# Moving the causal mask of stick-breaking attention from GpSimd and the scan into TensorE's scores

**Trace summary.** How to read it: one execution, slowest core, us unless ns; L and a number is a source line. 1 busy time by engine, 2 the same in 40 slices (tenths; PEclk the granted TensorE clock), 3 DMA queues, 4 the chain that set the end, 5 groups by cost and what they waited for, 6 DMA issues and landing times.

```text
span 768.2 us, 9526 instructions
## 1 busy us (share of the span) xinstructions
PE 710.5 (92%) x3371; PEld 589.8 (77%) x3371; DVE 532.8 (69%) x598; ACT 417.3 (54%) x447; POOL 88.1 (11%) x122
## 2 busy tenths in 40 slices
PE   4999999999999999999469999999999999968894
PEld 3888888888888888887148888888888888856783
DVE  4849486453365435745738999999999999966625
ACT  6482933452344442113218787777787877852713
POOL 2040411110111132001010010000000000004101
PEclk9999999999999999999759999999999999999998
DMA  8831314223123374402927899999999999887002
GB/s 244 263 115 56 110 55 147 87 96 110 56 90 118 108 285 139 140 25 89 417 96 277 345 421 411 403 415 413 412 418 418 408 421 405 324 303 270 3 1 110
DMA packets 55882, 173.32 MB, mean 226 GB/s; under 512 B 6792, under 2 KB 25768, under 8 KB 43432
## 3 DMA queue, kind: packets, MB, share of 16 engines
q1 hardware_dynamic: 46040, 146.13, 49.6%
q10 hardware_dynamic: 6352, 14.16, 5.0%
q0 software_dynamic: 3456, 12.58, 4.6%
HBM read 156.08 MB, written 16.78 MB: 225 GB/s over the span
## 4 chain that ended last, share of the span: by engine, by line
PE 82%; DVE 8%; ACT 3%; DMA 3%; issue 3%; POOL 1%; SPq 0%; POOLq 0%; DVEq 0%; ACTq 0%
PE bank L1569 25%; PE bank L1571 25%; PE bank L1570 24%; PE bank L1766 2%; DMA raw<-in_w_in_dram 1%; PE bank L1678 1%; PE bank L1800 1%; ACT whi L857 1%; PE bank L1732 1%; PE bank L1666 1%; DMA yg<-expert_out_scratch,slot_i 1%; PE bank L1667 1%; PE bank L1668 1%; DVE xc L1226 1%; DMA X<-h_scratch,idx_now 1%
## 5 line engine op out<-in xcount | busy, mean ns | idle before, releaser
L1155 DVE TENSOR_TENSOR wlo<-raw,whi 128x2048 fp32r<-128x2048 f32 x127 | 290.3, 2296 | 81.1 <-ACT whi L857 72.1
L857 ACT ACTIVATE whi<-raw 128x2048 fp32r<-128x2048 f32 x127 | 244.3, 1925 | 92.0 <-PE bank L1571 88.5
L1569 PE MATMUL bank<-hT_hi,whi 128*128 128x512 f32 x256 | 102.6, 401 | 4.1 <-DVE hT_lo L1179 4.1
L1569 PE MATMUL bank<-whi,XT_hi 128*128 128x512 f32 x256 | 103.5, 404 | 1.5 <-DVE XT_lo L1450 1.5
L1571 PE MATMUL bank<-hT_hi,wlo 128*128 128x512 f32 x256 | 101.2, 395 | 0.0
L1570 PE MATMUL bank<-hT_lo,whi 128*128 128x512 f32 x256 | 100.9, 394 | 0.0
L1571 PE MATMUL bank<-whi,XT_lo 128*128 128x512 f32 x256 | 100.8, 394 | 0.0
L1570 PE MATMUL bank<-wlo,XT_hi 128*128 128x512 f32 x256 | 100.5, 393 | 0.0
L1569 PEld LDWEIGHTS bank<-hT_hi,whi 128*128 128x128 f32 x256 | 48.9, 191 | 15.1 <-issue 4.3
L1569 PEld LDWEIGHTS bank<-whi,XT_hi 128*128 128x128 f32 x256 | 48.9, 191 | 11.4 <-DVE XT_lo L1450 1.9
L1571 PEld LDWEIGHTS bank<-hT_hi,wlo 128*128 128x128 f32 x256 | 48.8, 190 | 10.6
(11 more groups left out here) (255 smaller groups left out, 1227.5 us busy)
## 6 DMA issues: line engine op xcount, KB each, us to landing
raw<-in_w_exp_gate_dram SPq DMA_DIRECT2D x32, 1024.0 KB, 10.3
raw<-in_w_exp_up_dram SPq DMA_DIRECT2D x32, 1024.0 KB, 8.7
raw<-in_w_exp_down_dram SPq DMA_DIRECT2D x32, 1024.0 KB, 9.7
raw<-in_w_in_dram SPq DMA_DIRECT2D x18, 1024.0 KB, 5.2
expert_out_scratch<-Y SPq DMA_DIRECT2D x16, 512.0 KB, 5.8
gates_scratch<-stage ACTq DMA_DIRECT2D x16, 256.0 KB, 2.0
raw<-in_w_out_dram SPq DMA_DIRECT2D x4, 1024.0 KB, 5.1
raw<-in_w_ple_gate_dram SPq DMA_DIRECT2D x4, 1024.0 KB, 12.4
```

The source lines that it names most:

```text
L857: act.activation(whi[c % SPLIT_SLOTS][:], raw[raw_slot[c]][:], copy).then_inc(hi_ready, 1)
L1155: dve.tensor_tensor(wlo[c % SPLIT_SLOTS][:], raw[raw_slot[c]][:], whi[c % SPLIT_SLOTS][:].bitcast(F32), ALU.subtract).then_inc(lo_ready, 1)
L1569: pe.matmul(dst, lhs[0], rhs[0], start=first, stop=False)
```

**Starting point.**

| | before |
|---|---|
| median of 3 runs | 769.98 us (769.95 to 771.8) |
| profiled execution | 769.95 us, span 768.2 us |
| TensorE matmuls busy | 710.5 us (92%) |
| VectorE busy | 532.8 us (69%) |
| ScalarE busy | 417.3 us (54%) |
| GpSimd busy | 88.1 us (11%) |
| chain that ended last, share of TensorE | 82% |
| granted clock of TensorE, mean | 0.97 |

**Task.**

```python
def one_block(args):
    q_blk, start = args
    z = jnp.einsum('bhqd,bhkd->bhqk', q_blk, k).astype(jnp.float32) * scale
    q_pos = start + jnp.arange(Q_BLOCK)
    causal = key_pos[None, :] < q_pos[:, None]
    log_not = jnp.where(causal, jax.nn.log_sigmoid(-z), 0.0)
    suffix = lax.cumsum(log_not, axis=3, reverse=True) - log_not
    w = jnp.where(causal, jnp.exp(jax.nn.log_sigmoid(z) + suffix), 0.0)
    return jnp.einsum('bhqk,bhkd->bhqd', w.astype(v.dtype), v)
```

**Change tried.** For the block on the diagonal, a matmul adds a constant matrix to the scores in PSUM: `hidden`, which is 0 where the key is before the query and -1e30 elsewhere, times the identity. Then sigmoid gives beta = 0 and rest = 1 there. GpSimd's masks, the tile `unseen` and the semaphore `beta_masked` go away, and the scan multiplies by a column of ones in place of the maximum. The matmul contracts over 128 partitions; those of the scores around it contract over the 64 of one head. Two constants, `hidden` and a float32r identity, are made by VectorE at the start.

```diff
         ident = small("ident", [P, P])
+        ident_r = small("ident_r", [P, P], F32R)
...
-        unseen = small("unseen", [P, HALF])
+        hidden = small("hidden", [P, P], F32R)
...
-            step(pool.memset(unseen[:], 0.0))
-            step(pool.affine_select(out=unseen[:, HALF - P:], in_=unseen[:, HALF - P:], compare_op=ALU.is_gt,
-                                    fill=1.0, base=0, pattern=[[-1, P]], channel_multiplier=1))
...
-                elif job[0] == "z":
-
-                    for b in range(3):
-                        wait_read(pool, ("z", job[1], b))
-                        for i, _ in Z_IN[b]:
-                            d = beta[:, z_at[i] + P * i:z_at[i] + P * i + P]
-                            pool.affine_select(out=d, in_=d, compare_op=ALU.is_gt, fill=0.0, base=0,
-                                               pattern=[[-1, P]], channel_multiplier=1).then_inc(beta_masked, 1)
...
             dve.wait_ge(consts_made, 1)
+            dve.tensor_copy(ident_r[:], ident[:]).then_inc(consts_cast, 1)
             dve.tensor_copy(before_b[:].bitcast(BF16), before[:]).then_inc(consts_cast, 1)
             dve.tensor_copy(ones_b[:].bitcast(BF16), ones[:]).then_inc(consts_cast, 1)
+
+            dve.tensor_scalar(hidden[:], before[:], BIG, BIG, ALU.mult, ALU.subtract).then_inc(consts_cast, 1)
...
                             dve.tensor_tensor_scan(left[:, left_at[i]:left_at[i] + w][:, ::-1],
                                                    rest[:, z_at[i]:z_at[i] + w][:, ::-1],
-                                                   unseen[:, HALF - w:][:, ::-1], 1.0,
-                                                   ALU.mult, ALU.max).then_inc(left_ready, 1)
+                                                   ones[:, 0:1].broadcast_to([P, w]), 1.0,
+                                                   ALU.mult, ALU.mult).then_inc(left_ready, 1)
...
                             dve.wait_ge(left_ready, T * h + n)
-                            dve.wait_ge(beta_masked, T * h + n)
...
-            pe.wait_ge(consts_cast, 2)
+            pe.wait_ge(consts_cast, 4)
...
                             pe.matmul(zt, q[0], k[0], start=True, stop=False, skip_group_check=True)
+                            pe.matmul(zb[:, col + P * i:col + P * i + P], hidden[:], ident_r[:], start=False,
+                                      stop=False, skip_group_check=True)
                             pe.matmul(zt, q[0], k[1], start=False, stop=False, skip_group_check=True)
                             ins = pe.matmul(zt, q[1], k[0], start=False, stop=True, skip_group_check=True)
```

More of the change, by code:

```diff
@@ L487, in trunk @@
         rg_zeroed = sem("rg_zeroed")
-        beta_masked = sem("beta_masked")
         consts_made = sem("consts_made")
```

**Effect.** The kernel now needs 3.4% more time.

| | before | after |
|---|---|---|
| median | 769.97 us (769.28 to 771.8, 4 runs) | 795.46 us (794.79 to 796.17, 4 runs) |
| ratio of the times | | 1.0336, interval 1.0315 to 1.0356 |
| span of the profiled execution | 768.2 us | 794.4 us |
| granted clock of TensorE, mean | 0.970 | 0.953 |
| GpSimd busy | 88.1 us | 71.1 us |

A forecast was written before the change was run, and what follows sets the result against it. The prediction took TensorE's own instructions to set the time in the attention stretch. 12.2 us for 64 changes of height and 1.9 us for the columns, together 14 us, gave 784.0 us, between 775.0 and 787.0.

The forecast's parts named there:

- The change of height: Score matmuls of eight heads: 64 more switches between 64 and 128 partitions, about 0.19 us each, 12.2 us in all.
- The constant's own columns: Score stage, 32 added matmuls of 128 columns: 0.06 us each, 1.9 us in all; 3.5 us at most by the transposes.
- TensorE's clock: Attention stretch: the prediction does not mention the clock and gives it no term in the sum.
- What went away: GpSimd's 32 masks of 0.53 us, ready well before TensorE's transposes, behind two gate products: removing them is worth nothing.
- The rival, a switch that costs nothing inside a job and added columns that hide: Score stage: free switch, columns behind weight loads, evictions a little sooner: 769 us; chance of within 0.3% was 0.06.

**Why the prediction was right in direction and too low in size.**

The main cause of the 25.5 us is that a matmul over 128 partitions now stands between matmuls over 64 in the score stage, 32 times, which makes 64 more changes of height: that costs TensorE 10.4 us directly, and in three heads it brings its clock down, 6.3 us more. Two kernels that kept the 32 matmuls but not the changes of height, one with the constant over 64 partitions and one with the four of a head gathered, took 775.7 and 777.4 us, scaled by their ratio to before: 18 to 20 of the 25.5 us went with the changes. The account has three terms.

**The change of height, priced about right.** The prediction read 0.19 us from the two such changes that each head already had, and multiplied by 64: 12.2 us. The runs give 0.16 us. A head at full clock takes 16.7, 17.3 and 18.0 us with 0, 4 and 8 further changes, and eight heads at 1.30 us are 10.4 us. Two kernels close the other ways out: with the constant contracted over 64 partitions like its neighbours, and with all four constants of full height together ahead of a product of full height, a head took 16.7 us both times. "TensorEngine Tiling (Array Packing)" of the Trainium skill, section Key Properties, says that changing the tiling mode drains the TensorE. The trace agrees as far as it shows: at each such change the weight load begins only with its own matmul, and the change costs 0.16 us.

**The constant's own columns, priced too low.** The prediction took 0.06 us for 128 columns, a quarter of a 512-column matmul. The transposes, of the same size, had given it 0.11 us each as a bound, and that was the right price. Measured: 0.44 us for the four of a head where no height changes, 0.11 us each, 3.5 us in all in place of 1.9. The two errors cancel, and that is luck: 14 us were forecast for the stage, and 8 x 1.74 = 13.9 us were measured.

**TensorE's clock, left out.** This is the step that failed. The sum put the clock at nothing, without a word on it: each microsecond of the attention stretch was to run at the clock of before. In the trace of after the clock stands at 1.2 GHz for parts of five heads (counted from 0), matmuls of 512 columns follow each other in 0.43 us in place of 0.23, and that cost 11.9 us: 3.1, 1.6 and 1.6 us in heads 1, 5 and 7, and 4.5 and 1.1 us in heads 4 and 0. With it the account comes to 13.9 + 11.9 = 25.8 us, which is what the attention's output came late. The warning was in the profile before, where the clock fell behind the wait in head 0 (stretch, length, TensorE busy, granted clock, DMA share, GB/s):

```profile
108.00:110.00 2.00, 2.00 (x6) 0.50 0.00 0
```

What the engine did before it fell: in heads 1, 5 and 7 it went through a score stage in which eight changes of height left open 1.3 us, without one wait (3.85 us at full clock); the fall came in the last tile of the stage in head 1 and right behind the stage in heads 5 and 7. In the traces of those two kernels, of one with the constants once per bank (four further changes for a head), and of one with no constant, these heads kept the full clock. "TensorE: Matmul & The Clock Gate" of the Trainium skill, section "A second HAM failure mode: psum-queue depth-cycling", tells of a kernel whose short idles between groups of matmuls made the clock swing; the trace agrees for heads 1, 5 and 7, and not for heads 2, 3 and 6, which had the same holes and kept 1.00.

**What went away was worth nothing, as said.** With the constant matmul left out and all else changed, the kernel took 770.55 us, ratio 0.9981 to before (0.9963 to 0.9999), and its span was 768.3 us against 768.2. The 32 masks on GpSimd and the maximum in the scan ran beside gate products.

**The rival, a switch that costs nothing inside a job and added columns that hide (769 us), is refuted** by the open loads in the timeline and by the straight line.

Heads 0 and 4 are only half explained. Both follow a wait of 1.7 us for the eviction of v. Of their 5.6 us of clock, 2.5 and 3.4 us were still lost in the two kernels without the changes of height. In head 4 the clock held in the traces of the kernel before and of the one with no constant. It fell in the kernel after, with the constant at half height, gathered for each head or for each bank, and also with it left out of heads 0 and 4. So head 4 can lose its clock without a change of height of its own; that the moment of the wait decides fits these traces, but is not shown. The same program does not always keep its clock either: in 22 further runs of the kernel before its mean lay between 0.959 and 0.972, though never as low as the 0.948 to 0.956 of 12 runs of the kernel after. Why heads 2, 3 and 6 keep the clock in the kernel after is open too. With the constant left out of heads 0 and 4, heads 1, 5 and 7 came 3.4 to 6.5 us earlier and fell again; no run moved the start of a head alone.

**What to carry to other kernels.**

When a small matmul is put among others, compare the partitions it contracts over with those of its neighbours. If they differ, group such matmuls and place them beside work of their own height; here the four of a head cost 1.74 us scattered and 0.44 us gathered. Moving them is not free of risk for the result: with the four gathered behind all scores of a head, and with them behind the scores of each bank, the output was off by 0.086 (relative error), so a gathered order can change the result. And where TensorE sets the time, a few microseconds of thinned work can cost as much again through the clock, while the busy share stays at 93%: read the granted clock beside it, and widen the range on the slow side if the stretch stood near a fall before.

**What the hardware showed that was not expected.**

- A change of height costs 0.16 us on TensorE, though matmuls and loads on both sides are ready, and the matmuls' rows in the list of waits don't show it; only the weight loads' row does (5.7 us, 21 times, put down to issue).
- The granted clock fell in heads without any wait, in or right behind a stage whose further changes of height left open 1.3 us (3.85 us long at full clock; heads 1, 5, 7, but not 2, 3 and 6), and in no such head with half the changes (3.3 us long).
- The same instructions at the same place in the program ran at either clock: the scores of head 4 without a constant, behind the same wait of 1.7 us, kept 1.00 in one kernel and fell to 0.50 in another that reached them later and had constants in the heads before.
- 128 columns cost 0.11 us at full clock, in ten transposes in a row (1.09 us) and as a constant at half height among the scores alike, not a quarter of the 0.23 us of 512 columns.
